# Layer 1's rows picked in three bf16 parts, and expert 0 as layer 0's fixed first unit

## What was changed

In layer 1 each row block is divided into three bf16 parts (ScalarE rounds, VectorE subtracts), kept in a layout that needs no stride in the weights, and a pick multiplies each part by marks in bf16. Unit 0 is still picked in fp32, with marks made for it alone ahead of the others. In layer 0 expert 0 always gets rank 0. The slots of the ring are numbered anew, so that its gate, up and down go to the three slots of the projections' weights, and are issued as those come free. The ranking comes ahead of the norms. The marks of unit 0 are made from expert 0's column straight after the norms, and the lists of rows of the other units come after them, with their product in the middle of the first pick.

```diff
--- before.py
+++ after.py
@@ -231,7 +231,10 @@
         oh = carve(13312, E * P).rearrange("p (j n) -> p j n", j=2)
         ohb = [oh[:, j].bitcast(BF16) for j in range(2)]
         oh_first = carve(13824, NT * P).rearrange("p (i s) -> p i s", i=NT)
-        oh_all = [x[:, NL + j, :] for j in range(NL)]
+        oh_turn0 = [x[:, NL + j, 0:P] for j in range(NL)]
+        oh_all = [x[:, NL + j, P:P + E * P // 4].bitcast(BF16) for j in range(NL)]
+        thirds = [carve(2048 + 1536 * j, 1536).bitcast(BF16).rearrange("p (c k t) -> p c k t", c=3, k=KD) for j in range(NL)]
+        left = [carve(6144 + 1024 * j, 1024).rearrange("p (k t) -> p k t", k=KD) for j in range(NL)]
         small = sb("small", [P, 104])
         bf = sb("bf", [P, 2 * P + NT * E + 2 * NT], BF16)
         tri_b, ones_b = bf[:, 0:P], bf[:, P:2 * P]
@@ -265,6 +268,10 @@
         w_full = [sem(f"w_full{s}") for s in range(3)]
         w_used = [sem(f"w_used{s}") for s in range(3)]
         s_ids = sem("experts_ranked")
+        s_third1 = sem("first_third")
+        s_left = sem("left_of_first_third")
+        s_third2 = sem("second_third")
+        s_thirds = sem("rows_in_thirds")
         s_sel = sem("router_select_made")
         s_zero = sem("router_zeroed")
         s_modt = [sem(f"mod_turned_in_{l}") for l in range(DEPTH)]
@@ -394,9 +401,9 @@
         def wide(v):
             return v.rearrange("p (k n) -> p k n", k=KD)
 
-        pslot = [w_view(2), wide(z_flat[:, 0:4096]), wide(carve(9216, 4096)), w_view(0), w_view(1),
-                 wide(hT[:, :, :].rearrange("p k t -> p (k t)")), wide(carve(13312, 4096))]
-        PSLOT_OF_W = (3, 4, 0)
+        pslot = [w_view(1), w_view(2), wide(z_flat[:, 0:4096]), wide(carve(9216, 4096)),
+                 wide(hT[:, :, :].rearrange("p k t -> p (k t)")), wide(carve(13312, 4096)), w_view(0)]
+        PSLOT_OF_W = (6, 0, 1)
 
         def unit(l, t):
             return UNITS[l][TURNS[l][t]]
@@ -591,13 +598,19 @@
 
                 dve.scalar_tensor_tensor(out=r_w[:, c, 0:n], in0=ssum[:, c * n:(c + 1) * n], scalar=0.5,
                                          in1=den, op0=ALU.mult, op1=ALU.mult)
-            norms(range(n))
+            if S.l:
+                norms(range(n))
             dve.wait_ge(*S.at("pos", 1))
             lk(dve.tensor_copy(pos, bank[1][:, 0:ne]))
             lk(dve.tensor_copy(r_len, bank[1][:, ne:ne + E]))
             if S.l == 0:
                 rank_experts(dve, lk)
-            if S.l == 0:
+                norms(range(n))
+                lk(dve.scalar_tensor_tensor(out=r_turn0, in0=by_tile(pos)[:, :, 0:1], scalar=1.0,
+                                            in1=by_tile(mf)[:, :, 0:1], op0=ALU.add, op1=ALU.mult))
+                lk(dve.tensor_scalar(r_turn0, r_turn0, -1.0, None, ALU.add))
+                dve.tensor_tensor(oh_first, cst("iota").unsqueeze(1).to_broadcast([P, NT, P]),
+                                  r_turn0.to_broadcast([P, NT, P]), ALU.is_equal).then_inc(S["oh0"], 1)
                 slots_of(dve, lk, S).then_inc(S["ohr"], 1)
                 dve.wait_ge(*S.at("ix", 1))
                 lk(dve.tensor_reduce(rcol(824, U0), bank[2][:, 0:2 * U0].rearrange("p (c u) -> p u c", c=2), AX.X, ALU.add))
@@ -606,17 +619,31 @@
             lk(dve.scalar_tensor_tensor(out=posm, in0=pos, scalar=1.0, in1=mf, op0=ALU.add, op1=ALU.mult))
             lk(dve.tensor_scalar(posm, posm, -1.0, None, ALU.add))
             c = CAPS[S.l]
+
+            def marks(dst, j, m):
+                return dve.tensor_tensor(dst.rearrange("p (e s) -> p e s", e=m),
+                                         cst("iota")[:, 0:c].unsqueeze(1).to_broadcast([P, m, c]),
+                                         posm[:, j * E:j * E + m].unsqueeze(2).to_broadcast([P, m, c]), ALU.is_equal)
+
             for j in range(n):
-                ins = dve.tensor_tensor(oh_all[j].rearrange("p (e s) -> p e s", e=E),
-                                        cst("iota")[:, 0:c].unsqueeze(1).to_broadcast([P, E, c]),
-                                        posm[:, j * E:(j + 1) * E].unsqueeze(2).to_broadcast([P, E, c]), ALU.is_equal)
+                ins = marks(oh_turn0[j], j, 2)
             ins.then_inc(S["oh0"], 1)
+            for j in range(n):
+                dve.wait_ge(s_third1, j + 1)
+                dve.tensor_tensor(left[j], htok[j].rearrange("p (t k) -> p k t", k=KD), thirds[j][:, 0],
+                                  ALU.subtract).then_inc(s_left, 1)
+            for j in range(n):
+                marks(oh_all[j], j, E)
+            for j in range(n):
+                dve.wait_ge(s_third2, j + 1)
+                dve.tensor_tensor(thirds[j][:, 2], left[j], thirds[j][:, 1], ALU.subtract).then_inc(s_thirds, 1)
 
         def rank_experts(dve, lk):
 
             pairs_of = [P, E, E]
             lk(dve.scalar_tensor_tensor(out=r_key, in0=r_len, scalar=float(E), in1=cst("rank_e"),
                                         op0=ALU.mult, op1=ALU.add))
+            lk(dve.tensor_scalar(r_key[:, 0:1], r_key[:, 0:1], float(2 * E * NT * P), None, ALU.add))
             lk(dve.tensor_tensor(r_pairs, r_key.unsqueeze(1).to_broadcast(pairs_of),
                                  r_key.unsqueeze(2).to_broadcast(pairs_of), ALU.is_gt))
             lk(dve.tensor_reduce(r_rank, r_pairs, AX.X, ALU.add))
@@ -659,12 +686,6 @@
             lk(dve.scalar_tensor_tensor(out=r_in, in0=r_off, scalar=-0.5, in1=r_in, op0=ALU.is_gt, op1=ALU.mult))
             lk(dve.tensor_tensor(r_off, r_off, r_in, ALU.mult))
             lk(dve.tensor_reduce(first, r_off, AX.X, ALU.add))
-            lk(dve.scalar_tensor_tensor(out=r_both[:, :, 0:1], in0=first.unsqueeze(2), scalar=1.0,
-                                        in1=r_in[:, :, TURNS[0][0]:TURNS[0][0] + 1], op0=ALU.add, op1=ALU.mult))
-            lk(dve.tensor_tensor(r_turn0, r_both[:, 0:NT, 0:1], r_both[:, NT:2 * NT, 0:1], ALU.add))
-            lk(dve.tensor_scalar(r_turn0, r_turn0, -1.0, None, ALU.add))
-            dve.tensor_tensor(oh_first, cst("iota").unsqueeze(1).to_broadcast([P, NT, P]),
-                              r_turn0.to_broadcast([P, NT, P]), ALU.is_equal).then_inc(S["oh0"], 1)
             u2 = units_of.rearrange("p m (c u) -> p m c u", c=2)
             dve.tensor_scalar(u2[:, :, 0, :], r_in, cst("tok0")[:, 0:1], None, ALU.mult)
             dve.tensor_tensor(u2[:, :, 1, :], r_in, r_tile.rearrange("p c i -> p (c i)").unsqueeze(2).to_broadcast(by_unit),
@@ -1015,32 +1036,42 @@
                         sp.dma_start(w_view(s), cols(a["w_out"][l], B_OUT.index(b) * BLK, BLK)).then_inc(w_full[s], 16)
 
                 S = L[l]
-                if l == 0:
-                    sp.wait_ge(s_ids, 1)
-                    expert_of = {}
-                for at, (name, t, half) in enumerate(LOADS[l]):
+                expert_of = {}
+
+                def load(at):
+                    name, t, half = LOADS[l][at]
                     s, n = expert_load(l, name, t, half)
                     r = unit(l, t)[half]
-                    if at >= SLOTS:
-                        sp.wait_ge(p_used[s], n - 1)
-                    elif l == 0 and s == SLOTS - 1:
-                        sp.wait_ge(*S.at("ix", 1))
-                    elif l and s in PSLOT_OF_W:
-                        w = PSLOT_OF_W.index(s)
-                        wait_block_used(l, next(n for n in range(len(ORDER[l]), len(ORDER[l]) + 3) if n % 3 == w))
-                    elif l and s >= SLOTS - 2:
-                        sp.wait_ge(*S.at("lg", 1))
-                    elif l:
-                        sp.wait_ge(*S.at("mt", 2 * len(tiles(l))))
-                    if l == 0 and r not in expert_of:
-                        expert_of[r] = sp.value_load(ids[0:1, r:r + 1], min_val=0, max_val=E - 1)
-                    if l:
+                    if l or r == 0:
                         rows = a[name][l, r].rearrange("(p k) n -> p k n", p=P)
                     else:
+                        if r not in expert_of:
+                            expert_of[r] = sp.value_load(ids[0:1, r:r + 1], min_val=0, max_val=E - 1)
                         rows = a[name][l].rearrange("e (p k) n -> e p k n", p=P)[bass.ds(expert_of[r], 1)].rearrange(
                             "e p k n -> p (e k) n")
                     dst = down_view(pslot[s]) if name == "w_expert_down" else pslot[s]
                     sp.dma_start(dst, rows).then_inc(p_full[s], 16)
+
+                end = len(ORDER[l])
+                for n in range(end, end + 3):
+                    wait_block_used(l, n)
+                    load(PSLOT_OF_W[n % 3])
+                if l == 0:
+                    sp.wait_ge(s_ids, 1)
+                else:
+                    sp.wait_ge(*S.at("mt", 2 * len(tiles(l))))
+                load(2)
+                load(3)
+                if l:
+                    sp.wait_ge(*S.at("lg", 1))
+                load(4)
+                if l == 0:
+                    sp.wait_ge(*S.at("xt", 1))
```

(41 more changed lines are left out.)

## The computation

```python
scores = jax.nn.sigmoid(h.astype(jnp.float32) @ w_router.astype(jnp.float32))
sel = scores + router_bias.astype(jnp.float32)
grp_score = lax.top_k(sel.reshape(T, N_GROUPS, EXPERTS_PER_GROUP), TOP_K)[0].sum(-1)
best = jnp.argmax(grp_score, axis=-1)
in_group = (jnp.arange(N_EXPERTS) // EXPERTS_PER_GROUP)[None, :] == best[:, None]
_, idx = lax.top_k(jnp.where(in_group, sel, -jnp.inf), TOP_K)
w = jnp.take_along_axis(scores, idx, axis=-1)
w = w / jnp.sum(w, axis=-1, keepdims=True)
...
y = (jax.nn.silu(h @ wg) * (h @ wu)) @ wd        # for each expert, D_MODEL 1024, D_EXPERT 512
acc + g[:, None].astype(h.dtype) * y
```

## Baseline

| | |
|---|---|
| median of 3 runs | 1412.56 us (1412.22 to 1413.94) |
| profiled execution, its time and its span | 1415.32 us, 1413.6 us |
| TensorE (PE) busy | 1170.2 us, 83% |
| VectorE (DVE) busy | 499.9 us, 35% |
| ScalarE (ACT) busy | 368.6 us, 26% |
| queue of SyncE | 300.42 MB |
| DMA share, 600 to 650 us (expert stage of layer 0) | 1.01, at 425 GB/s |
| TensorE's waits for transfers, 553 to 790 us | 8.4 us (5.6 for gathered rows, 2.8 for weights) |
| products of the picks (L1355), records | 64 in layer 0, 256 in layer 1 |
| one operation that makes a 128x1024 block of marks (VectorE, L672) | 1.22 us |

### Profiler output for the unedited kernel

The page is one execution under the profiler, slowest core; times in us unless marked ns, Lnnn a source line. Parts: engine busy times, 40 slices in busy tenths (PEclk is TensorE's granted clock), DMA queues, the critical chain, the costliest instruction groups (busy, mean ns, idle before and its releaser), DMA issues. The chain is left out here.

```text
span 1413.6 us, 14947 instructions
## 1 busy us (share of the span) xinstructions
PE 1170.2 (83%) x5927; PEld 720.3 (51%) x5927; DVE 499.9 (35%) x1063; ACT 368.6 (26%) x796; POOL 147.7 (10%) x242
## 2 busy tenths in 40 slices
PE   3399899979998929998999807989799779999991
PEld 0186454668886816443443306745587545444540
DVE  0425655453334382010110145665456540000003
ACT  1233444543223210010010124445544300000001
POOL 2111112330000000010000020212300000000001
PEclk9599999999999968999999958999899879999996
DMA  9512468221320029999999751368255759999982
GB/s 334 202 42 115 186 247 313 61 89 61 123 91 25 0 97 430 426 425 424 428 427 427 305 188 46 141 253 282 89 179 196 280 204 390 429 428 428 428 367 105
DMA packets 64974, 343.30 MB, mean 243 GB/s; under 512 B 12848, under 2 KB 14912, under 8 KB 45440
## 3 DMA queue, kind: packets, MB, share of 16 engines
q1 hardware_dynamic: 54288, 300.42, 53.4%
q0 software_dynamic: 10320, 40.78, 7.6%
q10 hardware_dynamic: 288, 1.05, 0.2%
HBM read 327.98 MB, written 14.25 MB: 242 GB/s over the span
## 5 line engine op out<-in xcount | busy, mean ns | idle before, releaser
L1401 PE MATMUL bank<-wslot,arena 128*64 128x512 f32 (+1 forms) x672 | 258.8, 604 | 6.4 <-DVE arena L2072 4.5
L1063 PE MATMUL bank<-rounded 128*128 128x512 f32 (+2 forms) x560 | 215.1, 384 | 21.9 <-DVE rounded L1730 12.9
L1064 PE MATMUL bank<-rounded 128*128 128x512 f32 (+2 forms) x560 | 213.2, 381 | 0.0
L1065 PE MATMUL bank<-rounded 128*128 128x512 f32 (+2 forms) x560 | 212.9, 380 | 0.0
L1736 DVE TENSOR_TENSOR rounded<-wslot,rounded 128x512 fp32r<-128x512 f32 (+1 forms) x176 | 115.8, 664 | 202.0 <-ACT rounded L1462 201.8
L1401 PE MATMUL bank<-arena 128*64 128x512 f32 (+1 forms) x416 | 183.9, 596 | 1.9 <-DVE arena L2072 1.2
L1462 ACT CAST rounded<-wslot 128x512 fp32r<-128x512 f32 (+1 forms) x176 | 104.4, 595 | 227.5 <-PE bank L1065 218.8
L1401 PEld LDWEIGHTS bank<-wslot,arena 128*64 128x64 f32 (+1 forms) x672 | 85.3, 148 | 110.9 <-issue 104.8
L1063 PEld LDWEIGHTS bank<-rounded 128*128 128x128 f32 x560 | 108.2, 193 | 45.1 <-DVE rounded L1730 11.7
L1065 PEld LDWEIGHTS bank<-rounded 128*128 128x128 f32 x560 | 107.9, 193 | 20.1
L1064 PEld LDWEIGHTS bank<-rounded 128*128 128x128 f32 x560 | 108.3, 193 | 19.2
(11 more groups left out here) (269 smaller groups left out, 1268.8 us busy)
## 6 DMA issues: line engine op xcount, KB each, us to landing
wslot<-in_w_mod SPq DMA_DIRECT2D x24, 2048.0 KB, 8.0
wslot<-in_w_expert_gate SPq DMA_DIRECT2D x15, 2048.0 KB, 14.8
wslot<-in_w_expert_down SPq DMA_DIRECT2D x14, 2048.0 KB, 22.7
wslot<-in_w_expert_up SPq DMA_DIRECT2D x13, 2048.0 KB, 17.8
wslot<-in_w_in SPq DMA_DIRECT2D x12, 2048.0 KB, 9.2
arena<-in_w_expert_gate SPq DMA_DIRECT2D x9, 2048.0 KB, 18.4
arena<-in_w_expert_up SPq DMA_DIRECT2D x9, 2048.0 KB, 19.0
arena<-in_w_expert_down SPq DMA_DIRECT2D x8, 2048.0 KB, 18.6
```

The source lines that it names most:

```text
L1063: pe.matmul(dst, hi(k, i), w_hi[:, 0:n], start=k == 0, stop=False)
L1064: pe.matmul(dst, lo(k, i), w_hi[:, 0:n], start=False, stop=False)
L1065: ins = pe.matmul(dst, hi(k, i), w_lo[:, 0:n], start=False, stop=k == kn - 1)
L1401: ins = pe.matmul(dst[rows, :], lhs[:, k, rows], rhs(w[half][0]), start=first, stop=last)
```

## Expected

Weight transfers were taken to bound both expert stages. Layer 1's 5 us, less up to 2, and layer 0's about 7 us (4.4 surely) gave about 11 us together: 1401.5 us predicted, range 1393 to 1408.

## On the chip

Change in run time: -0.97%.

| | before | after |
|---|---|---|
| median of 3 runs | 1412.56 us (1412.22 to 1413.94) | 1399.1 us (1397.74 to 1401.11) |
| profiled execution, span | 1413.6 us | 1397.3 us |
| TensorE busy | 1170.2 us | 1144.5 us |
| VectorE busy | 499.9 us | 506.5 us |
| queue of SyncE | 300.42 MB | 300.42 MB |

The ratio is 0.9903 (95% interval 0.9883 to 0.9922), 13.5 us by the medians. The two spans differ by 16.3 us. Some of that belongs to the executions and not to the change: layer 0's load of w_uq (projection weights of its mixer), which comes ahead of everything that was changed, was issued at 90.01 us before and at 88.43 us after, and between 87.8 and 90.2 us in the other traces of this study. The times in the next table are therefore counted from that load.

What follows compares the result with a forecast made beforehand.

Steps and rivals of the forecast that it cites:

- An earlier first pick in layer 0, 4.4 us at the first free slot: Layer 0's first unit: pick starts at about 526 instead of 530.58 us, first slot free at about 553 instead of 557.33 us.
- Fewer weights waiting behind the ranking shorten TensorE's waits for transfers in layer 0: Layer 0's stage: a transfer backlog of about 3.5 us goes, removing part of TensorE's 8.4 us of waits; layer total about 7.
- Layer 1: faster picks are absorbed by the transfers: Layer 1's seven later picks: 7.8 us each falls to 3.5 to 4, but transfers absorb nearly all of nearly 30 us saved.
- the 3 us read from the hole in the transfers at its start: Start of layer 1's stage: DMA share 0.91 over 43 us, 3.9 us idle, of which 3 us was taken as gain.
- the up to 2 us taken off for it: Layer 1's stage: up to 2 us of the 5 us gain lost if the clock falls in the new short waits.
- Layer 1: marks for the first unit alone save 2 us: Layer 1's first pick: it waits for only an eighth of the marks, saving about 2 us.
- Layer 1: the parts are made behind the first pick: Layer 1's first unit: the bf16 parts are made behind the first pick; no separate size was given.
- An extra round: Layer 0: a pushed-out expert with over 64 rows reloads weights, about 1640 us; slower overall had chance 0.11.

## Looking back

### Why the prediction was right, and where its steps were off

**The main cause.** The kernel became 13.5 us faster (1412.56 to 1399.1 us), and the largest part, about half, comes from layer 0's first unit, which TensorE starts and ends earlier: in the two traces, counted from a load ahead of every changed line, its first slot comes free 7.2 us earlier. Two runs show what this needs. With the marks of the first pick made behind the slot arithmetic again, the first slot came free as late as before the change (467.24 us against 467.32). That kernel was 4.2 us slower than the changed one (1405.5 us, with a wide spread and overlapping intervals), and its trace ends 7.6 us later. With the marks early, but the three early weight loads taken away, it was 6.4 us slower (1406.1 us), with intervals apart. The second and third causes are a quicker end of layer 0's stage (3.4 us) and layer 1's part (3.6 to 4.7 us); the run for each of them shows where in the trace it lies, while its time overlaps the changed kernel's interval.

**An earlier first pick in layer 0, 4.4 us at the first free slot.** Right in kind, too small. The pick started 5.05 us earlier; the forecast from 530.58 to 526 us was 4.6. The first slot gained 7.2 us because the first gate also ran quicker, 7.84 us instead of 9.54 us: the granted clock there was 1.00 instead of 0.83. TensorE had idled 14.4 us ahead of the pick instead of 19.2 us, and with the marks alone moved back it idled 19.45 us and the clock was 0.83 again. The forecast took the pick and the gate at their old lengths.

**Fewer weights waiting behind the ranking shorten TensorE's waits for transfers in layer 0.** This step failed. The forecast said that the transfers' backlog of 3.5 us at the first free slot would go, and that 2.6 us of TensorE's 8.4 us of waits for transfers might go with it. The backlog did go: the last load issued ahead of that point landed 7.4 us behind it before the change, and 0.1 us ahead of it after. But the waits were 8.4 us before and 8.5 us after, the same two, one for gathered rows (5.6 and 6.6 us) and one for weights (2.8 and 1.9 us). The transfers run nearly without a hole there, but TensorE is also busy over 44 of 45 us, and the stage from its first free slot to its last stored rows took 252.8 to 253.3 us in four traces, with early loads and without. What the early loads do was not in the forecast: they keep the DMA engines clear for the stores of the normed rows, for which all engines wait before the first gate. With the early loads taken away, six weight loads stood ahead of these stores, the last one took 22.6 us to land instead of 2.9 us before the change, and TensorE stood still for 7.05 us ahead of the gate; its clock was 0.67 in the gate behind that wait, which took 10.9 us instead of 7.8 us. Without the early loads, the early ranking thus costs more at the first unit than the early marks gain.

**The end of layer 0's stage.** Missing from the forecast, and worth 3.4 us by the run below, 3.9 us by the traces. The slots were numbered anew so that the early loads fit, and this also changes which slots come free last. Layer 1's first three loads of projection weights were issued from 801.37 us on before, 9.2 us ahead of the store of the last unit's second half, and from 762.72 us on after. The store took 6.6 us to land before and 2.7 us after. With these three loads held back as before the change, it took 6.7 us again, and the kernel took 1402.3 us.

**Layer 1: faster picks are absorbed by the transfers.** Right. A pick fell from 7.9 to 2.85 us (the forecast had 3.5 to 4, without a row to work it out from), some 35 us of TensorE's time over seven. The stretch from the first free slot to the end of the program shrank from 255.97 to 252.16 us, by 3.8 us, close to the 3 us read from the hole in the transfers at its start. Over the first 43 us of it the DMA share rose from 0.93 to 0.99, and with layer 1's part put back it was 0.93 again and the stretch 255.82 us long. With only one of the three parts multiplied, a pick of 1.07 us, the kernel took 1398.3 us, no faster: TensorE only waited longer for weights, 31.7 us instead of 21.6 us. The clock did fall to 0.90 in the new short waits, and the up to 2 us taken off for it were not lost.

How much faster a pick becomes can be set beside the Trainium skill, "FP8 and Floating Point Precision", section "TensorE Precision Notes": it says that a true fp32 product takes four passes through the array. Counted so, with one pass for a bf16 product, three bf16 products would be worth three passes of four, and by this an estimate of a pick after is 5.9 us. The trace disagrees in size, with 2.85 us. A weight load took 335 ns in the fp32 pick and 98 ns in the bf16 one. The fp32 weights were also read with a stride and the bf16 ones without; no run here shows the share of each.

**Layer 1: marks for the first unit alone save 2 us.** Right at the pick, where TensorE waited 1.86 us less for the marks, but this step failed for the time, as nothing of it reached the first gate. From the issue of the last row store to the gate's start it was 11.79 us before and 11.65 us after; with layer 1's part put back, and with it the late marks, it was 11.78 us.

**Layer 1: the parts are made behind the first pick.** Right for the most part, but something else came out behind the pick. From the start of the first pick to the first free slot it was 17.59 us before and 19.33 us after, 1.7 us lost. VectorE's work on the parts ended at 1134.14 us, 0.4 us behind the pick. What the engines waited for was GpSimd, whose last store of normed rows, issued at 1124.71 us, landed 10.7 us later, at 1135.41 us; all engines went on at 1135.56, released by GpSimd's queue. Before the change the store took 2.9 us. With half of VectorE's work on the parts moved behind the stage's start, TensorE's wait only fell from 2.6 to 2.1 us and the kernel took 1397.8 us, not clearly faster; the engines again went on 0.2 us after this store had landed. No run moved the store itself, so that it is the cause is read from the traces and not shown by an experiment.

**An extra round.** The forecast's way to the other side, an expert with more rows than its place, did not come about: 48 weight loads were issued in layer 0 before and after the change, and none followed them.

**The sum.** The forecast was 11 us and 13.5 us came. That it lies so near is in part luck: the gate's clock (1.7 us) and the quicker end of layer 0's stage (3.4 us) were not in it, and they make up for the shorter waits in layer 0 and the early marks in layer 1 that brought nothing.

What the stores met may be compared with the Trainium skill, "DMA: Bandwidth & Descriptors", section "Queues, rings and completion order": it says that each DMA engine takes turns between the queues that have work for it, a packet at a time. If turns were equal shares, a 0.5 MB store would have half of 428 GB/s and be moved in about 2.4 us, by an estimate. The trace agrees that a store need not wait for all loads ahead of it: with the early loads taken away it landed at 545.35 us, and the last of the six loads issued ahead of it at 550.9 us. It doesn't agree with equal shares: the last store took 10.1 to 22.6 us with three to six weight loads issued ahead of it. No run here shows why.

### What to carry to other kernels

Where an expert stage is held by its transfers and TensorE nearly alike, an earlier transfer (in layer 0) or a still shorter pick (in layer 1) brought nothing here; time was won at the first unit's start, at a hole in the DMA share, and at the hand-over to the next stage. When loads are moved earlier, look for small stores that a barrier waits for and that were issued into idle DMA engines before; with six loads ahead of it, such a store took 22.6 us instead of 2.9. Where engines meet, ask what arrives last before costing an earlier start: layer 1's pick began 1.86 us sooner and its gate did not. A ring numbered anew changes which slot the next stage gets first, so read the next stage's first loads too before costing the change.

### What the runs showed of the hardware

A 0.5 MB store on GpSimd's queue landed in 2.9 us when the weight loads had not been issued or were done, in 10.1 to 10.8 us behind five loads in layer 1 (three traces), and in 14.4 us behind three and 22.6 us behind six loads (all issued within 5 us) in layer 0. In three traces all engines waited at their meeting point for GpSimd, and went on 0.15 to 0.3 us after its last store had landed. TensorE's granted clock in the first gate, which follows about 16 us of unbroken products, was 1.00 in five traces where it had idled 14.4 us ahead of these products, and 0.83 in the two traces where it had idled 19.2 and 19.45 us. In the trace where it had idled 14.4 us ahead of them and 7.05 us more behind them it was 0.67. No run changed the idle time alone. Executions of the eight kernels differed by up to 2.3 us ahead of any changed line (layer 0's load of w_uq at 87.8 to 90.2 us), more than several of the effects told here, so positions in two traces are to be compared from a common point.
